# A hybrid pooling and convolution layer: first tiles' work in another order, w_out folded in pieces by VectorE, the second tile's start and the last tile reordered

**Profiler page.** One profiled execution on the slowest core, in us unless ns is written; L12 is line 12 of the kernel. 1 busy time (PEld: TensorE's weight loads), 2 busy tenths in 40 slices (PEclk: granted clock), 3 DMA queues, 4 the chain that ended last, 5 costly groups with the idle time before them and its releaser, 6 DMA issues.

```text
span 587.1 us, 12738 instructions; the slowest of 8 cores (580.7 to 587.1 us)
## 1 busy us (share of the span) xinstructions
PE 517.5 (88%) x4130; PEld 269.9 (46%) x4130; DVE 369.5 (63%) x552; ACT 294.4 (50%) x393; POOL 339.3 (58%) x361
## 2 busy tenths in 40 slices
PE   0039998898999899999999999999999999998790
PEld 0034465346544455446544654465446544653340
DVE  2668645388289465676577558655765483557477
ACT  2342177454645438642965386446655565206240
POOL 7000032739758826882688467854785479338585
PEclk9997998988999999999999999999999999999795
DMA  8999999499521493349333943396238421652113
GB/s 142 191 176 153 193 228 202 96 178 212 226 36 62 124 240 120 76 140 229 133 73 114 218 175 73 96 199 211 37 115 190 132 37 73 188 210 37 73 67 148
DMA packets 68177, 82.51 MB, mean 141 GB/s; under 512 B 29937, under 2 KB 52081, under 8 KB 67986
## 3 DMA queue, kind: packets, MB, share of 16 engines
q1 hardware_dynamic: 58226, 66.03, 41.7%
q0 software_dynamic: 9888, 15.66, 17.6%
HBM read 64.57 MB, written 16.78 MB: 139 GB/s over the span
## 4 chain that ended last, share of the span: by engine, by line
PE 65%; DMA 10%; POOL 8%; DVE 6%; issue 6%; SPq 3%; ACT 2%; DVEq 0%; POOLq 0%; ACTq 0%
PE pF L411 33%; PE pF L480 16%; PE pF L433 6%; PE pF L456 4%; DMA wout<-w_out 3%; DMA ubuf<-wtab 2%; POOL wout L1238 2%; PE pF L482 2%; DMA v<-vsrc 2%; DMA xin<-x 2%; SPq L308 2%; SPq L314 1%; DVE arena L905 1%; POOL scr L1142 1%; PE pF L445 1%
## 5 line engine op out<-in xcount | busy, mean ns | idle before, releaser
L411 PE MATMUL pF<-hT,win 128*128 128x512 bf16 x1280 | 283.6, 381 | 0.7 <-DVE hT L991 0.7
L411 PEld LDWEIGHTS pF<-hT,win 128*128 128x128 bf16 x1280 | 125.1, 98 | 150.7 <-issue 4.4
L480 PE MATMUL pF<-wout,arena 128*128 128x512 bf16 x448 | 105.8, 379 | 0.0
L1142 POOL TENSOR_TENSOR scr<-ubuf 128x527 f32<-128x527 f32 x32 | 34.0, 1063 | 97.2 <-DVE arena L880 82.9
L1171 POOL TENSOR_TENSOR fball<-fball,gpbt 128x1024 f32<-128x1024 f32 x28 | 65.9, 2355 | 4.0
L480 PEld LDWEIGHTS pF<-wout,arena 128*128 128x128 bf16 x448 | 43.4, 98 | 51.4
L1169 POOL TENSOR_TENSOR fball<-fball,gpbt 128x1024 f32<-128x1024 f32 x28 | 66.0, 2357 | 1.7 <-ACT fball L669 1.4
L669 ACT ACTIVATE fball<-fball,fstat 128x1024 f32<-128x1024 f32 x28 | 34.6, 1239 | 45.0 <-POOL fstat L1131 45.0
L598 ACT ACTIVATE xn<-xin,lstat 128x1024 bf16<-128x1024 f32 x32 | 39.4, 1241 | 32.1 <-POOL lstat L1121 32.0
L880 DVE SCALAR_TENSOR_TENSOR arena<-scr,ubuf 128x512 bf16<-128x512 f32 x32 | 22.0, 688 | 49.2 <-POOL scr L1150 31.1
L840 DVE SCALAR_TENSOR_TENSOR vsrc<-pF,colt,arena 128x512 bf16<-128x512 f32 x32 | 35.9, 1139 | 26.5 <-PE pF L411 26.5
(11 more groups left out here) (131 smaller groups left out, 665.9 us busy)
## 6 DMA issues: line engine op xcount, KB each, us to landing
xin<-x SPq DMA_DIRECT2D x35, 512.0 KB, 8.0
fball<-x SPq DMA_DIRECT2D x28, 512.0 KB, 5.4
y<-fball SPq DMA_DIRECT2D x28, 512.0 KB, 2.8
win<-w_in POOLq DMA_DIRECT2D x5, 1024.0 KB, 52.5
v<-vsrc SPq DMA_DIRECT2D x64, 68.0 KB, 2.7
arena<-arena SPq DMA_DIRECT2D x64, 64.0 KB, 2.4
wout<-w_ada POOLq DMA_DIRECT2D x4, 512.0 KB, 17.9
arena<-w_ada POOLq DMA_DIRECT2D x4, 512.0 KB, 30.4
```

Source lines behind the costliest of these rows:

```text
L411: ins = e.matmul(bk[:], lhsT=win[:, kc, m * 128:(m + 1) * 128], rhs=hT[k % 2][:, kc, :], start=(kc == 0), stop=(kc == 7))
L480: e.matmul(bk[:], lhsT=lhs, rhs=wout[:, kc, h * 512:(h + 1) * 512], start=(kc == 0), stop=False)
L1142: ins = e.tensor_tensor(out=a[:, 1:W], in0=src[:, 1:W], in1=src[:, 0:W - 1], op=ALU.add)
```

**Timings so far.**

| | before |
|---|---|
| time, median of 3 runs | 586.38 us (586.33 to 587.14) |
| profiled execution's own time | 588.63 us |
| its span, slowest core (all cores) | 587.1 us (580.7 to 587.1) |
| granted clock, all cores | 0.967 to 0.977 |
| busy: TensorE, VectorE, GpSimd, ScalarE | 517.5, 369.5, 339.3, 294.4 us |

**Reference program.**

```
shift, scale, gate = split(silu(c) @ w_ada + b_ada)
h = LN(x) * (1 + scale) + shift
u_a | z_a | glu_b | z_b = split(h @ w_in + b_in)            # 512, 512, 1024, 512 wide
pooled = mean of u_a over trailing windows 2, 4, 8, 16 (one per group of 128 channels) - u_a
y_a = (group_linear(pooled) + b_pool) * ls_pool * silu(z_a)
v   = glu_b[:, :512] * sigmoid(glu_b[:, 512:])
y_b = (silu(LN(depthwise_conv31(v)) * g + b) @ w_pw + b_pw) * silu(z_b)
y   = concat(y_a, y_b) @ w_out + b_out
out = LN(2**0.25 * x + gate * y) * ln_post_g + ln_post_b
```

**Change tried.**

1. Start: the modulation matmuls of six of the eight parts of w_ada are ahead of the first transposes, two behind; the dummy matmuls behind them are 14 instead of 9.
2. Tile 0: two window sums and their pooling differences move ahead of the x statistics and of the convolution evictions; a third goes ahead of the convolution norm, and the pool engine copies halo v earlier.
3. wg is loaded in two halves, the second behind the first transfer of the norm (d_cn); w_out in two halves of four.
4. Tile 1: gate rows run behind u instead of ahead of it; all eight folds are VectorE's, in pieces of two, two and four; the memset of bprow is replaced by a constant row0. to_phases is issued ahead of an x load.
5. The output projection of tile 0 runs behind tile 2's sig groups instead of at the end of tile 1; so do its residuals, final activations and affines.
6. Tiles 2 to 7: the pooling difference 0 comes ahead of the convolution evictions, and two of the residuals follow each of the differences 1 and 2.
7. Last tile: the convolution norm comes ahead of the pooling difference 3; to_channels is split, four copies issued by SyncE and four by ScalarE; one output group of tile 6 instead of two is ahead of the last pointwise; two final activations move.

```diff
 # pf_groups: order of the PSUM banks (pe follows it)
         order += [("sig", k, j) for j in range(4)]
+        if k == 2:
+            order += [("op", 0, i) for i in range(8)]
...
+        order += [("u", k, j) for j in range(4)]
         if k == 1:
             order += [("gate", 0, 0), ("gate", 0, 1)]
-        order += [("u", k, j) for j in range(4)]
...
-                order += [("zb", k, j) for j in range(4)]
-                order += [("op", b, i) for i in range(4, 6)]
+                order += [("zb", k, j) for j in range(4)] + [("op", b, 4)]
                 order += [("pw", k, j) for j in range(4)] + [("gl", k, j) for j in range(4)]
-                order += [("op", b, i) for i in range(6, 8)]
+                order += [("op", b, i) for i in range(5, 8)]
 # sp
             def to_channels(k):
                 e.wait_ge(S["cnorm"], k + 1)
-                for q in range(NPH):
+                for q in range(NPH if k < NT - 1 else NPH // 2):
...
-                if more:
+                if more and k > 1:
                     load_x(nx + 3)
                 to_phases(k)
+                if k == 1:
+                    load_x(nx + 3)
 # pe
+            for kc in range(6):
+                mod_rows(kc)
             for q in range(4):
                 transposes(0, q)
-
-            e.wait_ge(S["siluc"], 2)
...
+            mod_rows(6)
+            mod_rows(7).then_inc(S["mod"], 1)
...
-            for n in range(9):
+            for n in range(14):
...
+                if k == 2:
+                    for i in range(8):
+                        out_proj(0, i)
                 for j in range(4):
                     in_proj("a", k, j, 8 + j)
                 pointwise(b)
                 for g in range(4):
                     group_linear(b, g)
+                for j in range(4):
+                    in_proj("u", k, j, j)
                 if k == 1:
                     gate_rows()
-                for j in range(4):
-                    in_proj("u", k, j, j)
 # act
-                if b >= 1:
+                if k > 2:
                     final(4 * (b - 1) + 3)
                 if more:
                     for s in range(3):
                         norm_x(nx + s)
+                if k == 2:
+                    for n in range(4):
+                        final(n)
                 for j in range(4):
                     u_out(k, j)
...
+                if not more:
+                    e.wait_ge(S["cnorm"], k + 1)
+                    for q in range(NPH // 2, NPH):
+                        e.dma_start(out=cnb[:, q].rearrange("p j t -> p (j t)"),
+                                    in_=cbf[NC16 * q:NC16 * (q + 1)].rearrange("p (g j) t -> p g (j t)", j=4)
+                                    ).then_inc(S["d_cn"], 16)
+                    final(4 * b)
+                    final(4 * b + 1)
                 zb_out(k, 0)
 # dve, tile 0
             stats_x(6)
+            pooled_out(0, 0)
+            pooled_out(0, 1)
             stats_x(7)
...
-            pooled_out(0, 0)
+            pooled_out(0, 2)
             conv_norm(0)
-            for g in range(1, 4):
-                pooled_out(0, g)
+            pooled_out(0, 3)
 # dve, tiles 1 to 7
                 if more:
-                    stats_x(nx)
-                    stats_x(nx + 1)
-                    stats_x(nx + 2)
+                    for s in range(3 if k > 1 else 2):
+                        stats_x(nx + s)
+                if k == 2:
+                    for i in range(8):
+                        residual(0, i)
                 for j in range(4):
                     glu(k, j)
+                if k == 1:
+                    stats_x(nx + 2)
...
+                    for i in range(4):
+                        conv_out(k, i)
+                    pooled_out(k, 1)
+                    e.wait_ge(S["d_wout"], 16 * 4)
+                    for kc in range(2):
+                        fold(kc)
+                    pooled_out(k, 2)
+                    conv_norm(k)
+                    for kc in range(2, 4):
+                        fold(kc)
+                    pooled_out(k, 3)
+                    e.wait_ge(S["d_wout2"], 16 * 4)
+                    for kc in range(4, 8):
+                        fold(kc)
+                else:
+                    pooled_out(k, 0)
+                    for i in range(4):
+                        conv_out(k, i)
+                    pooled_out(k, 1)
+                    residual(b, 0)
+                    residual(b, 1)
+                    pooled_out(k, 2)
+                    residual(b, 2)
+                    residual(b, 3)
+                    if more:
+                        pooled_out(k, 3)
+                    conv_norm(k)
+                    if not more:
+                        pooled_out(k, 3)
 # pool
+            e.wait_ge(S["uh"], 4)
+            e.wait_ge(S["wconv"], 8)
+            window_sums(0, 0)
...
-            e.dma_start(out=wg, in_=w_ada[:, 2048:3072].rearrange("(k p) n -> p k n", p=128)
+            e.dma_start(out=wg[:, 0:4, :], in_=w_ada[0:512, 2048:3072].rearrange("(k p) n -> p k n", p=128)
                         ).then_inc(S["d_wg"], 16)
+            window_sums(0, 1)
+            halo_v(1)
...
+            rs_x(9)
+            rs_x(10)
             e.wait_ge(S["mod"], 1)
             e.wait_ge(S["d_cn"], 128)
-            for kc in range(8):
+            e.dma_start(out=wg[:, 4:8, :], in_=w_ada[512:1024, 2048:3072].rearrange("(k p) n -> p k n", p=128)
+                        ).then_inc(S["d_wg2"], 16)
+            for kc in range(4):
                 e.dma_start(out=wout[:, kc, :], in_=w_out[kc * 128:(kc + 1) * 128, :]).then_inc(S["d_wout"], 16)
-
-            for k in range(1, NT):
+            rs_x(11)
+            window_sums(1, 0)
+            halo_v(2)
+            for kc in range(4, 8):
+                e.dma_start(out=wout[:, kc, :], in_=w_out[kc * 128:(kc + 1) * 128, :]).then_inc(S["d_wout2"], 16)
...
+            for n in range(13, 16):
+                rs_x(n)
...
+            rs_f(0)
+            rs_f(1)
+            affine(0)
+            rs_f(2)
+            affine(1)
+            rs_f(3)
+            affine(2)
+            rs_x(16)
+            affine(3)
```

More of the change, by code:

```diff
@@ L85, in pf_groups @@
         else:
-            mid = 4 if k > 1 else 0
-            order += [("cv", k, j) for j in range(4)] + [("op", b, i) for i in range(mid)]
+            mid = 4 if k > 1 else 8
+            order += [("cv", k, j) for j in range(4)]
+            if k > 1:
+                order += [("op", b, i) for i in range(mid)]
             if k < NT - 1:
@@ L487, in gate_rows @@
                 e.wait_ge(S["d_wg"], 16)
+                e.wait_ge(S["d_wg2"], 16)
                 for h in range(2):
@@ L501, in pe, with mod_rows @@
             ins.then_inc(S["trh"], 1)
+            def mod_rows(kc):
+                e.wait_ge(S["d_wa%d" % kc], 16)
+                for j in range(16):
+                    ins = e.matmul(bank("mod", 0, 0)[:, j:j + 1], lhsT=wa[kc][:, j * 128:(j + 1) * 128],
+                                   rhs=siluc16[:, kc:kc + 1], start=False, stop=(kc == 7 and j == 15))
+                return ins
+            e.wait_ge(S["siluc"], 2)
+            e.wait_ge(S["init"], 5)
+            e.matmul(bank("mod", 0, 0)[:, 0:16], lhsT=ident[:], rhs=zcol[:], start=True, stop=False)
+            for kc in range(6):
+                mod_rows(kc)
             for q in range(4):
                 transposes(0, q)
-            e.wait_ge(S["siluc"], 2)
-            bk = take("mod", 0, 0)
-            e.wait_ge(S["init"], 5)
-            e.matmul(bk[:, 0:16], lhsT=ident[:], rhs=zcol[:], start=True, stop=False)
-            for kc in range(8):
[L510 to L514, removed]
+            mod_rows(6)
+            mod_rows(7).then_inc(S["mod"], 1)
             wide = onesbf[:].unsqueeze(1).broadcast_to([128, 4, 128])
-            for n in range(9):
+            for n in range(14):
                 e.matmul(bank("sig", 0, 0)[:].rearrange("p (a b) -> p a b", b=128), lhsT=ident[:], rhs=wide,
@@ L553, in pe @@
                     group_linear(b, g)
+                for j in range(4):
+                    in_proj("u", k, j, j)
                 if k == 1:
                     gate_rows()
-                for j in range(4):
-                    in_proj("u", k, j, j)
                 for i in range(4):
                     conv(k, i)
-                mid = 4 if k > 1 else 0
-                for i in range(mid):
-                    out_proj(b, i)
+                mid = 4 if k > 1 else 8
+                if k > 1:
+                    for i in range(mid):
+                        out_proj(b, i)
                 if k == NT - 1:
@@ L574, in pe @@
                 else:
-                    for i in range(4, 6):
-                        out_proj(b, i)
+                    out_proj(b, 4)
                     pointwise(k)
@@ L579, in pe @@
                         group_linear(k, g)
-                    for i in range(6, 8):
```

(76 more changed lines are left out.)

21 lines of the change are left out of this document (9 added, 12 removed).

**Forecast.** TensorE, busy 88%, was taken to bound the kernel, so only its idle stretches and what follows them count. Gains of 4.4, 2.5, 3.5, 1.0 and 1.1 sum to 12.5 us (573.9 us); plus 1.1 us wait: 575.0 us, range 569.0 to 582.0.

**Outcome.** The kernel now needs 1.5% more time.

| | before | after |
|---|---|---|
| time, median | 586.76 us (586.33 to 587.37) | 595.01 us (593.21 to 597.05) |
| ratio after / before, 95% interval | | 1.0146 (1.0127 to 1.0164) |
| span of the profiled execution, slowest core (all) | 587.1 us (580.7 to 587.1) | 593.9 us (587.0 to 593.9) |
| from the last matmul to the end, eight cores | 14.3 to 15.0 us | 18.9 to 19.3 us |
| tile 1's pointwise starts, median of the cores | 186.3 us | 195.8 us |

The kernel became 1.5% slower, where 2% faster was forecast. Before and after are compared on the slowest core of each profiled execution, core 5 and core 4, unless a median of the eight is given.

What follows compares the result with a forecast made beforehand.

Steps and rivals of the forecast that it cites:

- The gate weights in halves: Before tile 0's pointwise: loading the second half behind the norm's transfer brings gate evictions forward and removes the first stop, 4.4 us.
- the v8 copies of tile 1: Before tile 1's convolution: gated copies start earlier, but TensorE arrives earlier too; 2.5 of 4.0 us gained.
- the start: Modulation matmuls: three quarters of their 3.5 us run while TensorE is idle, a longer warm-up eats part; 1.0 us gained.
- The v8 copies of tile 2: Before tile 2's convolution: pool engine free of folding and two affines ahead of the x statistics; 3.5 of 4.0 us gained.
- The last tile: Split transfer issues and a pooling product off the path, about 3 us; moved output group takes back 1.9; net 1.1 us.
- A new small wait in tile 2: Somewhere in tile 2, where eight residuals and four affines pile up: 1.1 us added to the time.
- The way to the other side: Gate weights' second half lands near 142 us, wanted at 127: 15 us stop, 589 us; slower by over 0.2% given 0.07.

**Why the prediction was wrong.**

The forecast was 575.0 us, 2% faster; measured were 595.01 against 586.76 us, 1.5% slower (1.0127 to 1.0164). On the slowest core the trace divides the 6.8 us of longer span like this: 5.5 us gained up to the end of tile 1's projections (158.9 to 153.4 us), 15.8 us lost between there and tile 1's pointwise, 4.2 us gained up to the end of tile 2's convolution, 3.9 us gained from there to the last matmul, 4.7 us lost behind it (14.3 to 19.0 us). Two places make the loss. Gains of single tests below are differences of ratios to the kernel before on the same chip, good to about 1.5 us unless said otherwise.

**Cause, first place: the output group of tile 6 behind the last pointwise.** With that group and its residual alone put back ahead of it the kernel took 587.48 us, ratio to the kernel before 0.9985 (0.9968 to 1.0001), against 1.0146: 9.4 us, more than the whole loss. The group, 1.95 us of TensorE, fills a stop there. Moved behind the pointwise it left a stop of 2.33 us, after which five of the eight cores ran the pointwise in 5.30 instead of 3.61 us. It also delayed the statistics of row block 26 (one of tile 6's four blocks of 128 tokens) by 12.6 us, so that the affine of block 25, the last scaling and shift, 4.7 us on GpSimd, which used to run at 547 us under TensorE's last pointwise, moved to 560 us, and all the others after it. The order of GpSimd's queue (affine 26 ahead of block 27's small statistics) turned this into a wait of VectorE of 4.8 us, on all eight cores. Swapping the order back removed that wait and yet shortened the part behind the last matmul by only 1.7 us (ratio 1.0105, at the edge of the noise), because the affines, still late, meet VectorE's closing products: the two pairs took 4.34 and 5.57 us, against 3.66 and 3.48 us in the kernel before and 1.4 us for a pair without GpSimd.

**Cause, second place: tile 0's output projection moved away while tile 2's inputs came later.** Its 15.6 us stood between tile 1's last and tile 2's first input projection. In the kernel before hT, tile 2's turned and scaled input, was ready at 155 us, and TensorE asked for it at 174 us. In the changed kernel it asked at 153.4 us and got it at 160.2 us, and the folded w_out (gate and ls multiplied in), wanted at 169.8 us, came at 173.3 us; with a low clock behind each stop (0.50, that is 1.2 GHz) that is 15.7 us. hT was late for two reasons of the same change: SyncE's transposes stood behind loads that wait for the gate rows, now behind u, and the fourth needed a row block whose load and statistics had moved back as well. With both put right the kernel took 587.99 us, ratio 1.0024 (1.0003 to 1.0045), 7.2 us less, and the stop for hT was gone on six cores and about 1 us on two. With only the transposes moved it took 590.91 us, ratio 1.0031 (1.0009 to 1.0052), and kept 0.3 to 3.9 us of the stop; in time the two can't be told apart. With the output group of the first place put back as well it took 580.26 us, ratio 0.9870: 16.2 us less than the changed kernel. Within the noise the two places add.

Still open: the stop before tile 0's output projection, which stayed (5.9 us) when hT was made early. The trace gives it to the six folds that VectorE runs behind the convolution norm, which waits for ScalarE's square root. That square root ran at 162.0 us in the kernel before and at 161.8 us in the changed one; what moved is the end of the folds, from 148.8 to 172.8 us. Folding ahead of the norm was not tried, and neither was the changed kernel with the output projection back in its old place; there TensorE would have asked for w_out at 153.4 us, before it was folded.

Step by step:
- *The gate weights in halves remove the stop before tile 0's pointwise, 4.4 us; the v8 copies of tile 1 gain 2.5 us; the start 1.0 us.* Forecast together 7.9 us, measured 5.5 us by the end of tile 1, on the slowest core as at the median of the cores. The directions are right. The stop before tile 1's convolution closed wholly on the slowest core (4.0 us instead of 2.5). What was missed there is a stop of 1.95 us before u (the banks of the pointwise are evicted late); six other cores still have a stop before the pointwise, for a bank (1.9 to 2.5 us); and the first projection now waits 3.8 us for its weights, so that the earlier modulation gave 0.7 us at the median (47.97 to 47.27 us).
- *The v8 copies of tile 2: 3.5 us.* Measured 4.0 us: 2.54 us of stop and 1.5 us of slow convolution gone.
- *The last tile: 3 us off the path, 1.9 given back, net 1.1 us gained.* This step failed: 3.9 us gained up to the last matmul and 4.7 us lost behind it are 0.8 us lost. On TensorE it was too cautious: counted from the end of tile 2's convolution the pointwise came 5.2 us earlier. But it priced the moved group as 1.9 us of TensorE only and followed it to no other engine, and leaving the group where it was is worth 9.4 us.
- *A new small wait in tile 2: 1.1 us.* This step failed by a factor of 14: 15.8 us. The prediction looked for it among the residuals and affines behind the moved projection, behind which TensorE has no stop up to tile 2's convolution; it did not ask what the projection had covered. The chains that end between 155 and 175 us were hidden before. Something was covered in the kernel before too: with the projection alone moved there it took 592.13 us, ratio 1.0071, through a stop of 6.6 to 8.3 us for sigmoid evictions.
- *The way to the other side: the second half of the gate weights lands near 142 us and TensorE stops 15 us for it, 589 us.* It did not happen. That half, issued at 109.4 us, landed 10.6 us later, and the gate matmuls start at 129.4 us without a stop. The time still ended beyond that figure, through other waits, so the range of 569 to 582 us was too sure by far.

**VectorE beside GpSimd, and the clock.** In the changed kernel a pair of VectorE's closing products, with two SBUF operands, takes 4.57 and 3.48 us while GpSimd's affines run and 1.39 us when they are done. Residuals with one operand in PSUM take 0.69 us each beside the same affines (at 574.1 us, for one). The Trainium skill, "SBUF — State Buffer", section "SBUF: two separate sides", says of the port pair that the two engines share that a VectorE instruction with two SBUF inputs and a GpSimd one that reads SBUF can't both have it: the one that starts first holds it for its whole length and the other blocks. By that rule these products wait for affine halves of 2.3 to 2.8 us, and the trace agrees. On the clock: behind the stops of 6.8 and 3.5 us the granted clock was 0.50, that is 1.2 GHz, and in the 2.4 us ahead of the last pointwise it was still 1.00. The Trainium skill, "TensorE: Matmul & The Clock Gate", section "What's actually happening", names these two levels, 1.2 GHz when idle and 2.4 GHz when busy; the trace agrees.

**What to carry to other kernels.**

Before moving a block of matmuls, list the chains on the other engines that end while it runs, with their end times, and set them against the time at which TensorE will ask without it; here 15.6 us of work at a tile's border was cover for all of them. For the last tile follow each moved group down to the engine that finishes its rows: here work that used to run under TensorE's last pointwise came back behind the last matmul, where nothing covers it. And SyncE's queue, which issues in order, carried one delayed wait (the gate matmuls, now done at 133 us) to the transposes behind it, so when a producer moves back look for what stands behind its waiters.

**What the runs showed that was not expected.**

- A stop of about 2.3 us before the last pointwise lowered the granted clock on some cores and not on others: the pointwise took 5.30 us on core 4 and 3.61 us on core 1 of the same execution (stops of 2.33 and 2.22 us). After 0.26 to 0.4 us it took 3.61 us on all sixteen cores of the two kernels with the output group back, after 5.6 to 5.9 us it took 5.2 to 6.0 us on all eight cores of the kernel before.
- Removing a wait of 4.8 us on VectorE at the end brought the end only 1.7 us closer to the last matmul: VectorE's next products then ran beside GpSimd's affines and took 4.34 and 5.57 us instead of 4.57 and 3.48 us.
- The square root that the folds wait for came no later than before (161.8 against 162.0 us). By the trace the folded w_out is 24 us later because of the folds' new place behind it.
- Four transposes on SyncE hold its queue 9.8 us when their inputs are there (13.0 us in the kernel before; 16.2 us in the changed one, where one input came late).
